# DeltaNet inversion: 8-row diagonal blocks by forward substitution on VectorE in place of join levels 0 to 2

## The edit

Levels 0 to 2 are no longer joined. Instead the diagonal 8x8 blocks (`SOLVE = 8`) are inverted by forward substitution, for the batch's three chunks:

1. GpSimd masks `mt` to the entries inside the 8-row blocks (the new mask 0).
2. VectorE sums that over the 16 blocks to `within`, 128x24 (one row of its block for each partition), and multiplies it out with the row selector `tk.sel` into `spread`, which also holds the rates (made in `prepare`).
3. TensorE multiplies `spread` (216 columns) by the block mask `tk.block`, so that each partition has all eight rows of its block, in bank 3.
4. VectorE copies the rates (`rate8`), multiplies (`coef`), and runs seven steps of three small multiply-adds, each step waiting for the one before it, into `acc`; then `acc` times the block mask gives z copy 1, 128x384.
5. TensorE transposes copy 1 and ScalarE copies it to copy 0 (`copy_z`), from where level 3 starts as before.

The fills, chain steps and splits keep their places. Masks per batch fall from 7 to 5, and the wait of a mask moves: 0 waits for `mt` alone and no longer for `qd`, and with it mask 3; mask 4 waits for the reduction.

```diff
+            blocks8 = lambda t: t.rearrange("p (b c) -> p b c", b=P // SOLVE)
...
+            for l in range(SOLVED, LEVELS):
...
+            dve.wait_ge(made, 5)
+            nc.vector.tensor_reduce(tk.sel[:], tk.ident[:].rearrange("p (b i) -> p i b", i=SOLVE), op=ALU.add, axis=AX.X)
...
             def mask(t, r, l):
+                i = max(l - SOLVED + 1, 0)
+                if i == 0:
+                    pool.wait_ge(made, t * 9 + 3 * r + 1)
+                    pool.wait_ge(wz_done, t * 12 + 4 * r)
+                elif i == 2:
+                    pool.wait_ge(solve, t * 30 + (10 * r + 1))
+                elif i > 2:
+                    pool.wait_ge(wz_done, t * 12 + (4 * r + i - 2))
...
-                        mask(t, r, l)
+                        for m in {0: (0, 3), 2: (4,), 3: (5,), 4: (6,)}.get(l, ()):
+                            mask(t, r, m)
...
             def join_z(t, r, l, pieces):
                 if l == 0:
+                    pe.wait_ge(spread_done, t * 3 + (r + 1))
+                    pe.matmul(ps[:, 3, 0:BATCHES * (SOLVE + 1) * SOLVE], tk.block[:],
+                              spread[:].rearrange("p c m i -> p (c m i)"), start=True, stop=True).then_inc(z_turned, 1)
+                if l == SOLVED - 1:
+                    pe.wait_ge(z_done, t * 15 + (5 * r + 1))
+                    pe.wait_ge(made, t * 9 + (3 * r + 3))
+                    for i in range(BATCHES):
+                        mm = pe.transpose(ps[:, 4, i * P:(i + 1) * P], z[:, par, 1, i], tk.ident[:])
+                    mm.then_inc(z_turned, 1)
+                if step < 0:
+                    pieces(r, l, "B")
+                    return
...
             def join(t, r, l):
+                if l == 0:
+                    dve.wait_ge(level_masked, t * 15 + (5 * r + 1))
+                    nc.vector.tensor_reduce(within[:], ...).then_inc(solve, 1)
+                    dve.wait_ge(solve, t * 30 + (base + 1))
+                    nc.vector.tensor_tensor(spread[:, :, 0:SOLVE], ...).then_inc(spread_done, 1)
+                elif l == 1:
+                    dve.wait_ge(z_turned, t * 6 + (2 * r + 1))
+                    nc.vector.tensor_copy(rate8[:], of_block[:, :, SOLVE]).then_inc(solve, 1)
+                    dve.wait_ge(solve, t * 30 + (base + 2))
+                    nc.vector.tensor_tensor(coef[:], of_block[:, :, 0:SOLVE], ...).then_inc(solve, 1)
+                    for m in range(SOLVE - 1):
+                        dve.wait_ge(solve, t * 30 + (base + m + 3))
+                        for j in range(BATCHES):
+                            op = nc.vector.scalar_tensor_tensor(out=acc[:, j, m + 1:], in0=coef[:, j, m, m + 1:],
+                                                                scalar=acc[:, j, m:m + 1], in1=acc[:, j, m + 1:],
+                                                                op0=ALU.mult, op1=ALU.add)
+                        op.then_inc(solve, 1)
+                elif l == 2:
+                    dve.wait_ge(solve, t * 30 + (base + 10))
+                    nc.vector.tensor_tensor(z[:, par, 1]..., acc..., tk.block..., ALU.mult).then_inc(z_done, 1)
+                if step < 0:
+                    return
...
                     for l in range(LEVELS):
+                        if r < BATCHES and l == 1:
+                            join(t, r, l)
                         if r > 0 and 2 * l < 9:
                             chain_step(t, r - 1, 2 * l)
-                        if r < BATCHES:
+                        if r < BATCHES and l != 1:
                             join(t, r, l)
```

More of the change, by code:

```diff
@@ L51 @@
 LEVELS = 7
+SOLVED = 3
+SOLVE = 1 << SOLVED
 RMS_EPS = 1e-6
@@ L480, in _, with from_block @@
             step(nc.gpsimd.memset(tk.joins[:], 0.0))
-            for l in range(LEVELS):
+            blocks8 = lambda t: t.rearrange("p (b c) -> p b c", b=P // SOLVE)
+            def from_block(t):
+                step(nc.gpsimd.affine_select(out=t, in_=t, compare_op=ALU.is_ge, fill=0.0,
+                                             base=0, pattern=[[-SOLVE, P // SOLVE], [0, SOLVE]], channel_multiplier=1))
+            step(nc.gpsimd.memset(tk.block[:], 1.0))
+            from_block(blocks8(tk.block[:]))
+            step(nc.gpsimd.affine_select(out=blocks8(tk.block[:]), in_=blocks8(tk.block[:]), compare_op=ALU.is_ge, fill=0.0,
+                                         base=SOLVE - 1, pattern=[[SOLVE, P // SOLVE], [0, SOLVE]], channel_multiplier=-1))
+            after = blocks8(tk.joins[:, 0])
+            step(nc.gpsimd.memset(after, 1.0))
+            from_block(after)
+            step(nc.gpsimd.affine_select(out=after, in_=after, compare_op=ALU.is_ge, fill=0.0,
+                                         base=-1, pattern=[[SOLVE, P // SOLVE], [1, SOLVE]], channel_multiplier=-1))
+            for l in range(SOLVED, LEVELS):
                 s = 1 << l
                 blocks = P // (2 * s)
-                view = tk.joins[:, l].rearrange("p (b h c) -> p b h c", b=blocks, h=2)
+                view = tk.joins[:, l - SOLVED + 1].rearrange("p (b h c) -> p b h c", b=blocks, h=2)
                 step(nc.gpsimd.memset(view[:, :, 1], 1.0))
@@ L763, in gdn_phase @@
         z = buf("z", [P, 2, 2, BATCHES, P], F32)
+        within = buf("within", [P, BATCHES, SOLVE], F32)
+        spread = buf("spread", [P, BATCHES, SOLVE + 1, SOLVE], F32)
+        rate8 = buf("rate8", [P, BATCHES, SOLVE], F32)
+        coef = buf("coef", [P, BATCHES, SOLVE, SOLVE], F32)
+        acc = buf("acc", [P, BATCHES, SOLVE], F32)
         att = buf("att", [P, 2, BATCHES, P], F32)
@@ L1181, in head @@
                             chain_step(t, r - 1, 2 * l)
+                        if r < BATCHES and l == SOLVED - 1:
+                            copy_z(t, r)
                         pieces(r, l, "B")
@@ L1286, in prepare @@
                     dve.wait_ge(chain, t * 27 + 9)
-                for i in range(BATCHES):
-                    c = 3 * r + i
-                    op = nc.vector.tensor_scalar(z[:, par, :, i], tk.ident[:][:, None, :].to_broadcast([P, 2, P]),
-                                                 hg[:, 0, c:c + 1], -1.0, ALU.mult, ALU.mult)
-                op.then_inc(z_done, 1)
+                minus_beta = hg[:, 0, 3 * r:3 * r + 3][:, :, None].to_broadcast([P, BATCHES, SOLVE])
+                sel = tk.sel[:][:, None, :].to_broadcast([P, BATCHES, SOLVE])
+                nc.vector.tensor_tensor(spread[:, :, SOLVE], sel, minus_beta, ALU.mult)
+                nc.vector.scalar_tensor_tensor(out=acc[:], in0=sel, scalar=-1.0, in1=minus_beta,
+                                               op0=ALU.mult, op1=ALU.mult)
                 dve.wait_ge(gam_done, t * 3 + (r + 1))
```

78 lines of the change are left out of this document (45 added, 33 removed).

## The computation

```python
kk = jnp.einsum('cbhik,cbhjk->cbhij', kc, kc)
A = jnp.where(strict, bc[..., :, None] * kk * gamma, 0.0)     # strictly lower triangular
Tm = lax.linalg.triangular_solve(eye + A, jnp.broadcast_to(eye, A.shape),
                                 left_side=True, lower=True, unit_diagonal=True)
u = jnp.einsum('cbhij,cbhjv->cbhiv', Tm, vc * bc[..., None])
w = jnp.einsum('cbhij,cbhjk->cbhik', Tm, kc * (bc * jnp.exp(decay))[..., None])
...
v_new = u_c - jnp.einsum('bhlk,bhkv->bhlv', w_c, S)           # scan over chunks
S = S * dl_c[..., None, None] + jnp.einsum('bhlk,bhlv->bhkv', kt_c, v_new)
```

## Baseline

| | us |
|---|---|
| median of three runs | 3499.21 (3496.5 to 3500.31) |
| the profiled execution | 3489.25 |
| its span, first to last instruction | 3487.2 |
| TensorE busy in the span | 3208.5 (92%) |
| VectorE busy | 1367.2 (39%) |
| GpSimd busy | 1225.7 (35%) |

### Profiler output for the unedited kernel

One profiled execution on the slowest core, in us unless ns is written; L12 is line 12 of the kernel. 1 busy time (PEld: TensorE's weight loads), 2 busy tenths in 40 slices (PEclk: granted clock), 3 DMA queues, 4 the chain that ended last, 5 costly groups with the idle time before them and its releaser, 6 DMA issues. The chain is left out here.

```text
span 3487.2 us, 56485 instructions
## 1 busy us (share of the span) xinstructions
PE 3208.5 (92%) x20770; PEld 3101.6 (89%) x20770; DVE 1367.2 (39%) x2586; ACT 848.1 (24%) x1773; POOL 1225.7 (35%) x1048
## 2 busy tenths in 40 slices
PE   5999999999986889999999979999877999999998
PEld 4889888888976889999999969999776999999997
DVE  4465556555543242233223243434323323223323
ACT  2343443343342111101110124444412110110012
POOL 3333333333313454433443152132044533434330
PEclk8999999999998999999999989999888999999999
DMA  3000100100002111111111120111021211111111
GB/s 126 25 12 22 28 21 7 28 21 21 8 3 83 42 49 52 44 48 36 54 48 42 49 44 20 23 34 32 2 98 30 61 48 42 48 48 44 40 36 50
DMA packets 200992, 137.26 MB, mean 39 GB/s; under 512 B 32056, under 2 KB 192624, under 8 KB 200368
## 3 DMA queue, kind: packets, MB, share of 16 engines
q1 hardware_dynamic: 200880, 135.63, 13.3%
HBM read 120.98 MB, written 14.63 MB: 39 GB/s over the span
## 5 line engine op out<-in xcount | busy, mean ns | idle before, releaser
L89 PE MATMUL ps<-act_hi,ffn_hi 128*128 128x352 f32 x2112 | 681.9, 323 | 3.7 <-DVE act_lo L235 3.7
L90 PE MATMUL ps<-act_lo,ffn_hi 128*128 128x352 f32 x2112 | 676.9, 321 | 0.0
L91 PE MATMUL ps<-act_hi,ffn_lo 128*128 128x352 f32 x2112 | 676.3, 320 | 0.0
L143 POOL TENSOR_TENSOR ffn_hi<-ffn_stage,one 128x512 fp32r<-128x512 f32 x264 | 291.4, 1104 | 813.5 <-PE ps L91 765.8
L89 PEld LDWEIGHTS ps<-act_hi,ffn_hi 128*128 128x128 f32 x2112 | 396.2, 188 | 4.4 <-ACT ffn_silu L403 4.2
L90 PEld LDWEIGHTS ps<-act_lo,ffn_hi 128*128 128x128 f32 x2112 | 396.8, 188 | 0.2
L91 PEld LDWEIGHTS ps<-act_hi,ffn_lo 128*128 128x128 f32 x2112 | 395.8, 187 | 0.0
L862 POOL TENSOR_TENSOR gdn_mt_level<-gdn_mt,joins 128x384 f32<-128x384 f32 x168 | 178.3, 1066 | 592.2 <-DVE gdn_qd L1301 305.0
L420 DVE TENSOR_TENSOR ffn_hid<-ffn_silu,ps 128x352 f32<-128x352 f32 x132 | 68.8, 522 | 783.7 <-PE ps L91 783.7
L145 POOL TENSOR_TENSOR ffn_lo<-ffn_stage,ffn_hi 128x512 fp32r<-128x512 f32 x264 | 342.2, 1296 | 20.6
L430 DVE TENSOR_TENSOR x<-x,ps 128x352 f32<-128x352 f32 x528 | 269.4, 519 | 187.1 <-PE ps L91 187.1
(11 more groups left out here) (310 smaller groups left out, 5861.0 us busy)
## 6 DMA issues: line engine op xcount, KB each, us to landing
ffn_stage<-in_ffn_w_gu SPq DMA_DIRECT2D x88, 512.0 KB, 3.9
ffn_stage<-in_ffn_w_down SPq DMA_DIRECT2D x44, 512.0 KB, 3.5
gdn_stage<-in_gdn_w_in SPq DMA_DIRECT2D x32, 512.0 KB, 4.3
x_kept<-x SPq DMA_DIRECT2D x2, 4224.0 KB, 12.7
x<-x_kept SPq DMA_DIRECT2D x2, 4224.0 KB, 13.2
ml_stage<-in_ml_w_in SPq DMA_DIRECT2D x16, 512.0 KB, 4.6
load_rows<-in_x_prompt SPq DMA_DIRECT2D x8, 512.0 KB, 4.5
gdn_out_stage<-in_gdn_w_out SPq DMA_DIRECT2D x8, 512.0 KB, 4.5
```

Source lines behind the costliest of these rows:

```text
L89: pe.matmul(out, w_hi, rhs_hi, start=first, stop=False)
L90: pe.matmul(out, w_hi, rhs_lo, start=False, stop=False)
L91: return pe.matmul(out, w_lo, rhs_hi, start=False, stop=last)
L143: nc.gpsimd.tensor_tensor(hi, st, one, ALU.mult).then_inc(self.hi_done, 1)
```

## Timing with the edit

The kernel now needs 0.52% less time.

The changed kernel takes 3477.26 us as a median of five runs, the kernel before 3496.5 in the runs beside it: a ratio of 0.9948, 95% interval 0.9932 to 0.9964. That is 19 us less, where 32 were forecast. In the profiles the heads, counted to the last join product of the last head (L965, now L1011), became 13.3 us shorter. Ahead of them 1.6 us were gained, which tells nothing: their start lies between 135.0 and 139.6 us in the twelve profiles of this case. Behind that product 3.2 us were lost, 1.9 of them in the end of the last head, whose instructions the change doesn't touch (the rest of the recurrence and the sum products).

The account below looks back on a forecast made before the run. TensorE bounds batches with pieces, except for waits at level 0; the last head is a latency chain. Seven heads at 3.2 us give 22, the last 9.5: 32 us, so 3499 becomes 3467 us, range 3437 to 3508.

Parts of the forecast that it names:

- First batches: First batch of each head with pieces: W of level 3 starts at 393.7 instead of 397.98, 4.3 us gained.
- The 0.3 for the clock: First batches: 0.3 us lost to TensorE falling to its lower clock after new waits.
- the clock's 1.6 us: Third batches of three heads before the change: time lost at 1.2 GHz after a 2.1 us wait, the clock price's upper limit.
- The solve: Seven steps of three small multiply-adds on VectorE: 3.6 us, between 2.5 and 5.3.
- Second batches: Second batches: late `spread`, then 4.8 us wait at chain step 3; 0.5 us lost, and 0.5 for the clock.
- Third batches: Third batches: gain 0, or 1.6 us in three heads at the lower clock, 0.7 on average; 0.5 off for the clock.
- The sign named for them: Second and third batches: TensorE would wait 4 to 5 us at chain step 3 for the state, their length about unchanged.
- The last head: Head without pieces, a chain of latencies: 3.5 us gained in its first batch, 3 in each other, 9.5 in all.
- The slower rival: GpSimd stretches the solve's steps in second and third batches by 3.3 us, 14 times: +46, net 3512; chance 0.18.
- the waits give the gain back: Second and third batches 2 us worse, by the clock and a late `spread`: 3493 to 3505, no change; chance 0.10.
- the steps overlap better: Solve on VectorE: seven steps take 2.5 us and the clock never falls, down to 3433; chance 0.19.
- TensorE isn't the limit: Levels 0 to 2: taking out products gives nothing even in the first batch; chance 0.03.

Follow-up runs that it names:

- kept busy: Changed kernel with 14 to 36 unused identity transposes on TensorE in its waits for `spread`, for the state ahead of chain step 3 and for z: 3455.7 us.
- the reduction first: Changed kernel with the reduction and the `spread` product ahead of the y of chain step 0 on VectorE in second and third batches: 3456.3 us.
- both moves: Changed kernel with reduction and `spread` ahead of the y of chain step 0, and solve and z ahead of the convolution's first step, on VectorE: 3451.0 us.
- the halves moved: Kernel with both moves, plus GpSimd's halves for the third and fourth weight block moved to levels 5 and 6 of the batch before: 3384.0 us.
- the solve moved: Changed kernel with the solve and z ahead of the convolution's first step on VectorE: 3431.3 us.

## Afterwards

### Why the prediction was right or wrong

- **First batches, right, but for the clock.** 4.3 us of gain were reckoned, and the rows give 4.05 at a clock of 1.00. Over seven heads it is 3.0 each, with 4.0 reckoned. The wait of 2.2 us at the new transposes is 2.11. The 0.3 for the clock was the first term that failed: kept busy, first batches are 10.8 us shorter, 1.5 each. I had taken the clock's 1.6 us to lie mostly beside waits; in first batches no wait follows, so it all counts.
- **The solve, right.** 3.6 us from a row with three overlapping multiply-adds became 3.64, and not by luck: the spacings are 0.14 and 0.25, where 0.13 and 0.25 were worked out. By the 58 cycles in the table of the Trainium skill (VectorE: DVE Perf Modes, section on the TRN2 errata) an operation would take 0.07 us, an estimate from that page, which itself says that this row under-predicts a single operation; the 21 take 0.173 each here.
- **Second batches, right in their order, and forecast half as bad as they were.** `spread` came 8.43 us after the start (8.3 reckoned), the state 16.5 (16.2), the wait 4.65 (4.8). The reason given for `spread` was GpSimd alone. The run with the reduction first shows that y, which waits for TensorE, made 1.3 of the 2.1 us that TensorE waits there, so the time of `spread` was right in part by luck. The loss was 2.0 us, with 1.0 reckoned: 1.0 without the clock (35.0 us against 34.0, kept busy) where I had 0.5, and 1.0 for the clock where I had 0.5. Of the half microsecond in the first of these, the convolution is a part: from the end of `spread` to `rate8` it took 3.6 us where I had 2.8, and the state came 0.3 us late.
- **Third batches, right in sign.** 0.2 us of gain each were reckoned, and 0.7 measured, tails included. As reckoned, the gain lies in the three heads whose third batch ran at the lower clock before (55.3, 55.3 and 54.6 us, now 52.5 to 52.9); the other four became 0.4 us longer each. The sign named for them failed: at chain step 3 TensorE waits 2.2 us in six of seven, and not 4 to 5.
- **The last head was the step that failed most**: 9.5 us reckoned, 1.4 measured to its last join product, and 0.5 lost with its end. Its first batch shows why:

```profile
974.27 0.56 DVE L1351 TENSOR_TENSOR gdn_mt<-ps,gdn_gam 128x384 f32<-128x384 f32 x1 [0.47 <-ACT gdn_gam L1170]
977.02 0.36 DVE L1373 TENSOR_TENSOR gdn_spread<-gdn_within,sel 128x192 f32<-128x192 f32 x1
977.43 0.63 PE L990 MATMUL ps<-gdn_spread,block 128*128 128x216 f32 x2 [2.22 <-DVE gdn_spread L1373]
983.00 0.90 PE L997 MATMUL ps<-ident,gdn_z 128*128 128x128 f32 x3 [4.94 <-DVE gdn_z L1396]
983.70 1.38 PE L945 MATMUL ps<-gdn_o_rs,ones 128*128 128x352 f32 x2
984.87 1.49 PE L981 MATMUL ps<-gdn_z,gdn_mt_level 128*128 128x128 f32 x6
```

  From the end of `mt` to W of level 3 it is 10.0 us where 8.5 were reckoned, so W comes 2.2 us earlier than before, and not 3.5: mask, reduction and `spread` took 2.55 for 1.77, since I left the starts out, and behind the wait of 4.94 transposes, sum product and W ran at 1.2 GHz, W in 1.49 for 0.83. In the second and third batch W of level 3 comes 1.7 and 0.2 us earlier, where I had taken 3 each without laying them out; there TensorE waits 2.25 and 3.10 us for `spread`, and 2.6 and 2.7 for the state. Of these 4.1 us, 2.7 went again between the W of level 3 and the last join product, at a granted clock of 0.87 to 0.93 where it was 1.00 before, and 1.9 in the end, at 0.78. A head without pieces has nothing that keeps TensorE at work, and I gave the clock no term there. Kept busy, with both moves and the halves moved, the last head gains 5.3 us to its last join product; without the transposes that kernel gains nothing there (84.4).
- **The slower rival** (GpSimd stretches the steps, 3.3 us) was not met in this kernel, for the reason given against it: the convolution delays the solve until the halves are over. Its mechanism is real. With the solve moved the steps took 4.95 and 5.93 us. Only the 3.3 was too much; 2.3 is the most that was seen. They did not wait for the whole of GpSimd's work beside them, but lost about 0.8 us for each us of it: 1.3 for 1.7 and 2.3 for 2.9. The Trainium skill (SBUF — State Buffer, Who interferes with whom) says that a reduction never locks GpSimd out or is locked out; the traces agree: L1370 took 0.82 to 0.93 us in every place of every run, while `spread` behind it took 0.36 to 1.16.
- **The other rivals.** That the waits give the gain back was met in second batches, which became 2.0 us worse, and not in third ones. That the steps overlap better was not met (0.14 us and not 0.08 from one to the next). That TensorE isn't the limit is refuted by the 4.05 us of a first batch.
- **The sum**: seven heads 22.4 reckoned, 11.9 measured; last head 9.5 and 1.4. For the seven heads the terms without the clock add up to 31.5 us, and with TensorE kept at work they gained 29.7. The clock's terms add up to 9.1 us, and keeping TensorE at work brought 17.8 back. So of the 10.5 us missing there the clock is 8.7; the other 8 are the last head's. On the profile, for which the terms were worked out, the forecast was 3457 us and the execution took 3477. That the median missed by 10 us and not by 20 is luck: I added the 10 us by which the median lay above the profile before, and now the two are equal.

### What to carry to other kernels

A product taken from a busy engine is worth its time only if what replaces it is ready in time: lay the substitute out in the order of its own engine's queue, and look at what stands ahead of it and behind it there. Moves in one queue need not add; one that brings work earlier can bring it beside another engine's traffic. Here the two moves alone gave 21 and 46 us, together 26, and with the halves out of the way 93. A new wait on TensorE can cost twice, by its length and by the slower clock behind it, unless another wait covers that; where it can't be filled with work of the kernel, work that nobody needs can pay, and only where there is a wait. Before a gain is put down to an edit, look whether it lies in the stretches that the edit touches.

### What was not expected of the hardware

The same wait does not always cost the clock. In the kernel with the solve ahead, second batches wait 3.1 us at the same place in the first six heads. Two neighbouring heads:

```profile
614.00:646.30 32.30, 27.11 (x206) 26.62 (x205) 21.95 (x57) 7.57 (x21) 10.55 (x9) 1.00 0.06 16
726.57:761.55 34.98, 29.79 (x205) 29.29 (x204) 22.03 (x57) 7.57 (x21) 10.48 (x9) 0.90 0.05 15
```

One stays at 1.00, as four others do, and the other falls to 0.90 and lasts 2.7 us longer. First batches with a wait of 2.11 us do both as well, 28.9 and 30.5. What decides between them is not settled by these runs.
